# A hybrid SSM and RG-LRU encoder layer on 8 cores: the recurrence's convolution one channel pair earlier with a third buffer, and the order of the own tiles written out anew

## The edit

The convolution buffers of an own tile rotate over three places (`gen` 8, 10, 6, then 8 again), pair 1 is projected, convolved and written ahead of the rounds, pairs 2 and 3 one round earlier than before. The loops over the rounds are replaced by written-out orders on TensorE, ScalarE and VectorE. The same operations are issued, but for the places; the orders of the output norm (`first_wo_norm`, `wo_norm`) and of the FFN down with the next tile's start (`ffn_down`) are also rearranged on the three engines, and the events that free the weight slots are moved with them.

```diff
-    def xcf2(p):
+    def xcf2(ti, p):
+        if MODES[ti] == "F":
+            return two_at({0: 8, 1: 10, 2: 6, 3: 8}[p])
         return two_at(8 + 2 * (p % 2))
...
     def lx_gens(ti, p):
+        if MODES[ti] == "F" and p >= 2:
+            return ("lx_hc", ti, 0) if p == 3 else ("xb_fn", ti, pairs(ti)[4 if ti == F0 else 3][1])
...
# TensorE, own_tile
             z_chunk(ti, 0, 1, zk1, zw1, 2)
-            to_tokens(ti, 0, ssd_at())
             z_chunk(ti, 1, 1, zk1, zw1, 3)
+            lx_pair(ti, 1, lw, 0)
             z_chunk(ti, 2, 1, zk1, zw1, 2)
+            to_tokens(ti, 1, ssd_at())
             z_chunk(ti, 3, 1, zk1, zw1, 3)
...
+            ri(ti, 0)
             to_tokens(ti, 3, ssd_at())
+            ri(ti, 1)
             ly_pair(ti, 0, yw, 1)
+            lk, lw = weights(ti, "lx", 1)
             gates(ti, 0, gw, 0)
             y_diag(ti, 0)
-            for r in range(3):
-                if r == 1:
-                    lk, lw = weights(ti, "lx", 1)
-                lx_pair(ti, r + 1, lw, 0)
-                state_in(ti, r)
-                front(ti, r + 1)
-                ly_pair(ti, r + 1, yw, 1)
-                gates(ti, r + 1, gw, 0)
-                y_off(ti, r + 1)
-                y_T(ti, r)
-                ri(ti, 2 * r + 3)
-                ri(ti, 2 * r + 2)
-                y_diag(ti, r + 1)
-            state_in(ti, 3)
+            lx_pair(ti, 2, lw, 0)
+            state_in(ti, 0)
+            front(ti, 1)
+            ly_pair(ti, 1, yw, 1)
+            gates(ti, 1, gw, 0)
+            ri(ti, 2)
+            ri(ti, 3)
+            y_off(ti, 1)
+            y_T(ti, 0)
+            y_diag(ti, 1)
+            lx_pair(ti, 3, lw, 0)
+            state_in(ti, 1)
+            ly_pair(ti, 2, yw, 1)
+            gates(ti, 2, gw, 0)
+            front(ti, 2)
...
+            ri(ti, 6)
+            ri(ti, 7)
+            y_off(ti, 3)
+            y_T(ti, 2)
+            y_diag(ti, 3)
             gates(ti, 4, w2, 0)
             gates(ti, 5, w2, 1)
+            state_in(ti, 3)
...
# ScalarE, own_tile (before: lru_exps r, lx_in r+1, state_out, y_square, y_r,
# seg_exps r+1, lx_cast r+1, ly_out, gates_out, y_T_out, lru_gates r+1)
+            lx_cast(ti, 0)
+            lx_in(ti, 1)
...
+            lru_exps(ti, 0)
+            lx_in(ti, 2)
+            seg_exps(ti, 1)
+            state_out(ti, 0)
+            y_square(ti, 0)
+            y_r(ti, 0)
+            lx_cast(ti, 1)
+            ly_out(ti, 1)
+            gates_out(ti, 1)
+            lru_gates(ti, 1)
+            y_T_out(ti, 0)
+            lx_cast(ti, 2)
+            y_square(ti, 1)
+            lx_in(ti, 3)
+            y_r(ti, 1)
+            lru_exps(ti, 1)
+            ly_out(ti, 2)
+            state_out(ti, 1)
+            gates_out(ti, 2)
+            seg_exps(ti, 2)
+            lru_gates(ti, 2)
+            y_T_out(ti, 1)
+            lru_exps(ti, 2)
+            seg_exps(ti, 3)
+            y_square(ti, 2)
+            lx_cast(ti, 3)
+            y_r(ti, 2)
+            ly_out(ti, 3)
+            state_out(ti, 2)
+            gates_out(ti, 3)
+            lru_gates(ti, 3)
...
# VectorE, own_tile (before, per round: y_sum, lru_ix, y_gate, state, cb_out r+1, lru_b,
# lx_conv r+1, y_norm, lru_scan, xs_decay r+1, lru_keep, mix_weights r+1, y_scale r+1, lru_y)
+            lx_conv(ti, 1)
             y_scale(ti, 0)
...
+            y_sum(ti, 0)
+            y_gate(ti, 0)
+            lru_ix(ti, 0)
+            state(ti, 0)
+            lru_b(ti, 0)
+            cb_out(ti, 1)
+            lx_conv(ti, 2)
+            mix_weights(ti, 1)
+            lru_scan(ti, 0)
+            y_norm(ti, 0)
+            y_scale(ti, 1)
+            y_sum(ti, 1)
+            y_gate(ti, 1)
+            lru_keep(ti, 0)
+            lru_y(ti, 0)
+            xs_decay(ti, 1)
+            lru_ix(ti, 1)
+            lx_conv(ti, 3)
+            state(ti, 1)
+            lru_b(ti, 1)
...
# ScalarE, wo_norm
             wo_out(ti, 0)
-            wo_r(ti, 0)
             wo_out(ti, 1)
+            wo_r(ti, 0)
+            wo_r(ti, 1)
             wo_out(ti, 2)
-            wo_r(ti, 1)
             norm_in(2, ti, 0)
-            wo_out(ti, 3)
             norm_r(2, ti, (0,))
...
```

More of the change, by code:

```diff
@@ L825, in down_block, with xb_own @@
             tally.same(("w_free", k), ("dn", ti, h, kb, j))
+        def xb_own(ti, i, w):
+            normalised(ti)
+            xb_pair(ti, i, w)
         def ffn_down(ti):
@@ L844, in ffn_down @@
                 norm_T(1, nx, 1, 5)
+                down_block(ti, 0, 1)
+                kb, wb = weights(nx, "xb", 2)
                 norm_T(1, nx, 2, 6)
                 norm_T(1, nx, 3, 7)
-                down_block(ti, 0, 1)
+                xb_own(nx, 0, wb)
+                kx, wx = weights(nx, "xb", 0)
                 dt_in(nx, 6)
-                kb, wb = weights(nx, "xb", 2)
-                xb_pair(nx, 0, wb)
                 down_block(ti, 0, 2)
+                xb_own(nx, 1, wb)
                 decays(nx, 4)
[L853 to L857, removed]
+                xb_own(nx, 2, wx)
                 sums(nx, 6)
                 ky, wy = weights(nx, "xb", 1)
-                xb_pair(nx, 4, wy)
-                xb_pair(nx, 3, wx)
+                tally.same(("w_free", kb), ("xb", nx, XB_PAIRS[1][0]))
+                xb_own(nx, 3, wx)
+                down_block(ti, 1, 0)
                 tally.same(("w_free", kx), ("xb", nx, XB_PAIRS[3][0]))
+                xb_own(nx, 4, wy)
+                xb_own(nx, 5, wy)
                 down_block(ti, 1, 1)
-                xb_pair(nx, 5, wy)
                 tally.same(("w_free", ky), ("xb", nx, XB_PAIRS[5][0]))
@@ L871, in ffn_down @@
             xb_pair(nx, 1, wb)
+            kx, wx = weights(nx, "xb", 0)
             decays(nx, 6)
-            tally.same(("w_free", kb), ("xb", nx, XB_PAIRS[1][0]))
             down_block(ti, 0, 1)
-            kx, wx = weights(nx, "xb", 0)
+            sums(nx, 4)
             xb_pair(nx, 2, wx)
[L877 to L880, removed]
             xb_pair(nx, 3, wx)
             tally.same(("w_free", kx), ("xb", nx, XB_PAIRS[3][0]))
+            ky, wy = weights(nx, "xb", 1)
+            down_block(ti, 0, 2)
+            xb_pair(nx, 4, wy)
+            tally.same(("w_free", kb), ("xb", nx, XB_PAIRS[1][0]))
             down_block(ti, 1, 0)
             xb_pair(nx, 5, wy)
+            down_block(ti, 1, 1)
             tally.same(("w_free", ky), ("xb", nx, XB_PAIRS[5][0]))
-            down_block(ti, 1, 1)
             first_front(nx)
@@ L922, in own_tile @@
             if ti == F0:
                 y_T(ti - 1, 3)
-            ri(ti, 1)
-            ri(ti, 0)
             to_tokens(ti, 2, ssd_at())
             y_off(ti, 0)
+            tally.same(("w_free", lk), ("lx", ti, 2))
+            gk, gw = weights(ti, "mg", 0)
+            ri(ti, 0)
             to_tokens(ti, 3, ssd_at())
-            yk, yw = weights(ti, "ly", 0)
+            ri(ti, 1)
             ly_pair(ti, 0, yw, 1)
-            gk, gw = weights(ti, "mg", 0)
+            lk, lw = weights(ti, "lx", 1)
@@ L954, in own_tile @@
-            state_in(ti, 3)
-            k2, w2 = weights(ti, "mg", 2)
+            lx_pair(ti, 2, lw, 0)
+            tally.same(("w_free", lk), ("lx", ti, 4))
+            state_in(ti, 0)
+            front(ti, 1)
+            ly_pair(ti, 1, yw, 1)
+            gates(ti, 1, gw, 0)
+            tally.same(("w_free", gk), after("mg", ti, 1))
+            ri(ti, 2)
+            ri(ti, 3)
+            y_off(ti, 1)
+            tally.same(("w_free", yk), after("ly", ti, 3))
+            y_T(ti, 0)
@@ new lines, in own_tile @@
+            yk, yw = weights(ti, "ly", 1)
+            y_diag(ti, 1)
+            lx_pair(ti, 3, lw, 0)
+            state_in(ti, 1)
+            gk, gw = weights(ti, "mg", 1)
+            ly_pair(ti, 2, yw, 1)
+            gates(ti, 2, gw, 0)
+            front(ti, 2)
+            k2, w2 = weights(ti, "mg", 2)
+            k3, w3 = weights(ti, "mg", 3)
+            ri(ti, 4)
+            y_off(ti, 2)
+            tally.same(("w_free", gk), after("mg", ti, 2))
+            y_T(ti, 1)
+            ri(ti, 5)
@@ L956, in own_tile @@
+            tally.same(("w_free", yk), after("ly", ti, 5))
+            y_diag(ti, 2)
+            state_in(ti, 2)
+            front(ti, 3)
+            ly_pair(ti, 3, yw, 1)
+            gates(ti, 3, gw, 0)
+            ri(ti, 6)
+            ri(ti, 7)
+            tally.same(("w_free", lk), ("lx", ti, 6))
+            y_off(ti, 3)
+            y_T(ti, 2)
+            y_diag(ti, 3)
             gates(ti, 4, w2, 0)
             gates(ti, 5, w2, 1)
+            state_in(ti, 3)
             tally.same(("w_free", k2), after("mg", ti, 5))
-            k3, w3 = weights(ti, "mg", 3)
+            ssd_k[0] = 2
@@ L960, in own_tile @@
+            tally.same(("w_free", gk), after("mg", ti, 3))
             gates(ti, 6, w3, 2)
-            ssd_k[0] = 2
             y_T(ti, 3)
             gates(ti, 7, w3, 0)
```

(141 more changed lines are left out.)

132 lines of the change are left out of this document (40 added, 92 removed).

## The computation

```python
h = rmsnorm(x, mix_pre_norm)
u = h @ w_in                              # split: z | x,B,C | dt | ly | lx | gates
# SSD branch (Mamba-2, chunked)
xbc = silu(causal_dwconv(u_xbc, conv_w, conv_b));  dt = softplus(u_dt + dt_bias)
y = ssd_chunked(xh, dt, a, bm, cm) + d_skip * xh
y_a = group_rmsnorm(y * silu(u_z)) * norm_w
# recurrent branch (RG-LRU)
gate = gelu(u_y);  xc = causal_dwconv(u_x, lru_conv_w, lru_conv_b)      # 4 taps
r = sigmoid(block_diag(xc, wr) + br);  i = sigmoid(block_diag(xc, wi) + bi)
a = exp(-8 * r * softplus(-lam));  bx = sqrt(1 - a**2) * i * xc
h_t = a_t * h_{t-1} + bx_t;  y_b = h * gate
# merge and FFN
m = sigmoid(g_a) * (y_a @ P_a) + sigmoid(g_b) * (y_b @ P_b)
x = x + rmsnorm(m @ w_out)
x = x + rmsnorm((gelu(conv3(h2 @ w_up_gate)) * conv3(h2 @ w_up_val)) @ w_down)
```

## Baseline

| what | value |
|---|---|
| time, median of 3 runs | 1710.93 us (1710.81 to 1714.06) |
| the profiled execution's own time | 1707.01 us |
| its span, slowest core (core 4) | 1705.5 us |
| spans of the 8 cores | 1697.4 to 1705.5 us |
| mean granted TensorE clock, by core | 0.951 to 0.956 |
| TensorE matmul busy | 1464.5 us (86%) |
| VectorE busy | 1220.0 us (72%) |
| ScalarE busy | 1117.7 us (66%) |
| ScalarE table loads | 109, 1283 ns each |
| chain that ended last | PE 60%, ACT 14%, DVE 12%, issue 11% |

### Its profile

How to read it: one execution, slowest core, us unless ns; L and a number is a source line. 1 busy time by engine, 2 the same in 40 slices (tenths; PEclk the granted TensorE clock), 3 DMA queues, 4 the chain that set the end, 5 groups by cost and what they waited for, 6 DMA issues and landing times.

```text
span 1705.5 us, 26622 instructions; the slowest of 8 cores (1697.4 to 1705.5 us)
## 1 busy us (share of the span) xinstructions
PE 1464.5 (86%) x8850; PEld 774.0 (45%) x8850; DVE 1220.0 (72%) x1766; ACT 1117.7 (66%) x1988; POOL 200.9 (12%) x258
## 2 busy tenths in 40 slices
PE   3685949479889798999799999988999999799998
PEld 1342424234445477544445444444554444446443
DVE  1889898997695567466966875589578566975862
ACT  3689897987893565448945764599267447954652
POOL 6003110100000023100000340000023200000340
PEclk9878888798999999999999999999999999999999
DMA  9999999999425324244254333422643334243442
GB/s 182 153 232 124 140 112 136 106 126 174 120 75 180 117 100 144 105 173 149 72 174 151 148 148 124 173 99 100 207 155 123 141 141 149 74 160 137 148 149 99
DMA packets 79947, 235.36 MB, mean 138 GB/s; under 512 B 5442, under 2 KB 51778, under 8 KB 60484
## 3 DMA queue, kind: packets, MB, share of 16 engines
q1 hardware_dynamic: 31828, 194.56, 33.4%
q0 software_dynamic: 47984, 39.10, 21.9%
HBM read 259.10 MB, written 47.19 MB: 180 GB/s over the span
## 4 chain that ended last, share of the span: by engine, by line
PE 60%; ACT 14%; DVE 12%; issue 11%; DMA 2%; POOL 1%; DVEq 0%; ACTq 0%; POOLq 0%
PE ps_pair L402 36%; PE ps_pair L822 7%; ACT s_gen L1020 5%; DVE s_gen L1608 4%; PE ps_pair L647 3%; PE ps_pair L761 3%; PE ps_pair L500 3%; ACT L1020 2%; DMA s_slot<-w_in 2%; ACT s_regA L1020 2%; ACT s_ya_tok L1020 2%; DVE s_h_tok L1608 1%; PE ps_pair L837 1%; DVE s_ybuf L1605 1%; DVE s_gen L1750 1%
## 5 line engine op out<-in xcount | busy, mean ns | idle before, releaser
L1608 DVE SCALAR_TENSOR_TENSOR s_gen<-ps_pair,s_cvec,s_gen 128x510 f32<-128x510 f32 (+3 forms) x690 | 465.5, 741 | 97.0 <-ACT s_edge L1020 91.3
L402 PE MATMUL ps_pair<-s_regB,s_slot 128*128 128x512 bf16 (+2 forms) x1968 | 411.4, 366 | 22.7 <-DVE s_gen L1608 8.8
L402 PE MATMUL ps_pair<-s_hT,s_slot 128*128 128x512 bf16 (+2 forms) x1552 | 331.9, 368 | 23.4 <-DVE s_gen L1608 5.4
L1020 ACT ACTIVATE s_gen<-ps_pair,s_cvec 128x512 f32<-128x512 f32 x294 | 212.0, 772 | 200.1 <-PE ps_pair L402 155.0
L402 PEld LDWEIGHTS ps_pair<-s_regB,s_slot 128*128 128x128 bf16 x1968 | 189.6, 98 | 227.9 <-issue 29.9
L402 PEld LDWEIGHTS ps_pair<-s_hT,s_slot 128*128 128x128 bf16 x1552 | 147.8, 98 | 188.8 <-issue 36.6
L2257 POOL TENSOR_TENSOR s_regA<-s_gen 128x512 bf16<-128x512 f32 x96 | 124.8, 1300 | 733.9 <-ACT s_gen L1020 731.4
L1020 ACT ACT_TABLE_LOAD x109 | 139.8, 1283 | 31.0 <-POOL s_cst L2332 11.7
L822 PE MATMUL ps_pair<-s_slot,s_regA 128*128 128x512 bf16 x672 | 153.7, 389 | 2.9 <-POOL s_regA L2257 2.9
L1020 ACT ACTIVATE s_ya_tok<-ps_pair 128x512 bf16<-128x512 f32 (+2 forms) x49 | 36.5, 744 | 181.3 <-PE ps_pair L647 132.0
L1020 ACT ACTIVATE s_gen<-s_gen 128x512 f32<-128x512 f32 (+1 forms) x144 | 112.5, 781 | 18.3 <-DVE s_gen L1608 13.7
(11 more groups left out here) (222 smaller groups left out, 2148.0 us busy)
## 6 DMA issues: line engine op xcount, KB each, us to landing
s_slot<-wscr SPq DMA_DIRECT2D x145, 1024.0 KB, 6.8
s_x_tok<-x SPq DMA_DIRECT2D x36, 512.0 KB, 10.6
wscr<-w_up POOLq DMA_DIRECT2D x12, 1024.0 KB, 100.9
out<-s_x_tok SPq DMA_DIRECT2D x16, 512.0 KB, 2.8
wscr<-w_down POOLq DMA_DIRECT2D x6, 1024.0 KB, 121.0
s_slot<-w_in POOLq DMA_DIRECT2D x4, 1024.0 KB, 32.2
wscr<-w_in POOLq DMA_DIRECT2D x4, 1024.0 KB, 56.7
wscr<-w_in POOLq DMA_DIRECT2D x8, 512.0 KB, 121.8
```

Source lines behind the costliest of these rows:

```text
L402: mm = pe.do.matmul(out, w[:, kc, co:co + 128], act_T[:, kc, cs], start=(kc == 0), stop=(kc == 7))
L1020: return act.do.activation(out=out, in_=in_, func=func, **kw)
L1608: return dve.do.scalar_tensor_tensor(out=out, in0=a, scalar=s, in1=b, op0=op0, op1=op1)
```

## Expected

VectorE was taken to pace the rounds, ScalarE close behind. Per own tile +3.6 us later start, -4.0 for taps, some -1 of VectorE idle: about -1.4, over four tiles -5.6, giving 1705.5 us, between 1694 and 1714.

## On the chip

Slower: a run takes 0.52% more time than it did.

The changed kernel takes 1721.6 us (median of 6) against 1711.7 us (median of 6) on the same chips; the ratio is 1.0052, 95% interval 1.0035 to 1.0070. It is slower by 0.5%, where 1705.5 us had been forecast, and outside the range. In some executions of either kernel the cores of one die run at a lower granted clock and the time is several per cent longer; the two medians of 6 hold one such run each, the ratios and the times of the experiments none. The profiled execution took 1716.37 us, with a span of 1714.8 us (core 5).

A forecast was written before the change was run, and what follows sets the result against it.

The forecast's parts named there:

- The pace of the rounds: Own tile's rounds: VectorE sets the pace, ScalarE follows closely; moving pair 1's taps out gives 4.0 us back per tile.
- The cost ahead of the rounds: Ahead of an own tile's rounds, where TensorE is full: pair 1's projection makes the rounds start about 3.6 us later.
- What VectorE's idle time would give back: Own tile's rounds: some 1 of the 2.8 us that VectorE idles is won, as its order follows what arrives.
- The added table load: Round 2 on ScalarE: an exp between two tanh groups may cost one more table load of 1.28 us.
- The norm and the FFN down: Rearranged output norm and FFN down: counted as zero, as TensorE is nearly full there and the pieces are the same.
- The strongest way to the other side: Rounds: ScalarE becomes the limit and cannot use its idle time; tiles end about 2 us later, 1720 us with a norm slip.
- A slower kernel: Whole kernel: slower by over 0.2%, chance 0.24.

The follow-up runs named there:

- The own tile's part alone: Kernel before with three buffers, pair 1 ahead and written-out rounds, output norm and FFN down in the old order: 1722.45 and 1725.70 us against 1711.5 us.

## Review

### Why the prediction was wrong

The prediction said: an own tile pays 3.6 us ahead of the rounds, because pair 1's projection moves into a stretch where TensorE is full, and gets 4.0 us back in the rounds, because VectorE sets their pace and pair 1's three taps leave them. Its two windows of the last tile, 1405 to 1440 and 1440 to 1512 us, are not the two stages: the rounds run from 1434.95 to 1515.30 us. Cut there, the readings stand: TensorE is busy 27.54 of 27.78 us ahead of the rounds, and in them VectorE 75.86 and ScalarE 74.13 of 80.35.

**The pace of the rounds, the step that failed.** Rounds with VectorE busy 75.7 and ScalarE 75.2 of 80.0 us were read as VectorE's. They are held by two engines at once. With only the taps left out, VectorE had 4.03 us less to do per tile, and the rounds of tiles 2 to 4 took 80.1, 81.2 and 81.0 us instead of 80.1, 80.3 and 80.3 (tile 2 at a granted clock of 1.00 as before, the other two at 0.96), the kernel 0.9993 of its time (0.9981 to 1.0005). With only ScalarE relieved, by 9.3 us of busy time (31 table loads fewer in the kernel), they took 80.6, 80.0 and 79.9 us and the kernel 0.9992 (0.9981 to 1.0003). Each relief alone is worth next to nothing, since the other engine needs the same time: without the taps ScalarE waits as long as before, 3.5 us in tile 2, and VectorE waits for ScalarE instead. What relieving both would bring in the old order was not measured. The new order relieves both, ScalarE by less, and what came back was nearer to ScalarE's share. In the last tile VectorE had 3.8 and ScalarE 1.2 us less to do and the rounds were 1.75 us shorter; with one table load fewer as well ScalarE had 2.3 us less and they were 2.5 us shorter. In tile 2 ScalarE's 1.5 us gave 0.8 and, with the load gone too, its 2.6 us gave 1.0. The Trainium skill, "Perfetto Trace Analysis", section "Identifying the Most-Contended Engine", advises to optimize the engine with the highest occupancy first; by that rule VectorE, 0.5 us ahead of ScalarE, would have been the one to relieve. The trace gave nothing for it, so the measurement decides: a lead of 0.5 us over the next engine is no limit of its own.

**The cost ahead of the rounds** was right in kind and too small. With 16 products added at that place and nothing else, it grew by 3.4 to 3.5 us per tile and the rounds took up none of it; the kernel took 1.0107 of its time. In the changed kernel the stretch grew by 5.6, 4.8 and 4.1 us in tiles 2 to 4: 3.45 for the projection, the rest from new waits, 1.21 us for the B tokens in tile 2 and 0.57 us for ScalarE in tile 3 the longest. In tile 1 it did not grow (37.4 to 36.8 us); there TensorE had stood idle for 4.3 of the 44.6 us between its first product of this stage and the rounds, so the projection found room.

**The main cause of the measured outcome** follows from the two: the lead pays its cost in full in three of the four own tiles and gets little back, because ScalarE needs the rounds' time as much as VectorE does. With the taps left out and the 16 products added together, in the old order, the kernel took 1.0065 (1.0041 to 1.0089) of its time; the real change has 13.9 us more ahead of the rounds and 2.9 us less in them, where 16 had been forecast from the taps. In tile 3 the changed rounds also met a lower clock, 0.94 to 0.96 on average on all eight cores where it had been 1.00: on four cores they took 78.9 to 79.1 us, on the other four 80.6 to 80.9, no less than the 80.3 to 80.4 before. What sets the two groups apart was not looked into. The own tile's part alone took 1722.45 and 1725.70 us against 1711.5.

**What VectorE's idle time would give back**, 1 us per tile by the prediction, went the other way. VectorE's waits of 0.3 us or more in the rounds of the last tile, without the first one for round 0's products, in the changed kernel and then in the kernel before:

```profile
1454.36 1.23 DVE L1657 TENSOR_TENSOR s_gen<-s_gen 128x1024 f32<-128x1024 f32 x1 [0.85 <-ACT s_gen L1050]
...
1491.91 0.69 DVE L1657 TENSOR_TENSOR s_ybuf<-s_ybuf,ps_pair 128x512 f32<-128x512 f32 x1 [0.34 <-PE ps_pair L591]
...
1508.11 1.29 DVE L1657 TENSOR_TENSOR s_ybuf<-ps_pair,s_exb 128x512 f32<-128x512 f32 x2 [0.81 <-PE ps_pair L577]
...
1516.81 1.28 DVE L1657 TENSOR_TENSOR s_ssm_state<-s_ssm_state,ps_pair 128x512 f32<-128x512 f32 x2 [1.48 <-PE ps_pair L568]
```
```profile
1443.07 1.23 DVE L1605 TENSOR_TENSOR s_gen<-s_gen 128x1024 f32<-128x1024 f32 x1 [0.84 <-ACT s_gen L1020]
...
1509.23 1.41 DVE L1608 SCALAR_TENSOR_TENSOR s_ya_tok<-s_ybuf,s_stat,s_rowb 128x512 bf16<-128x512 f32 x2 [0.82 <-ACT s_stat L1020]
```

They add to 3.5 us, against 1.7, both on ScalarE, in the kernel before. Three of the four are now for TensorE. The two longest of these, 0.81 and 1.48 us, are for the last chunk's `y_off` and `state_in` products, which stand later in the new order. That the new order, and not the buffers, makes these waits was not tried by itself.

**The added table load** was foreseen, and the load is there. Taken away with the order kept, it shortened the rounds of the four tiles by 2.5 us in sum, and the kernel still took 1.0055 (1.0030 to 1.0079) of its time before. It is a part of the loss at most, not what decided.

**The norm and the FFN down, counted as zero,** are a gain of 0.4%: alone they took 0.9960 (0.9944 to 0.9975) of the time. In tiles 2 and 3 the FFN down became 3.3 and 5.0 us shorter: TensorE's waits of 1.40 and 1.44 us are gone, and with them the lower clock behind, so that it is busy 1.9 and 3.6 us less for the same products. ScalarE also makes two table loads fewer in each. This is an error of the sum in the other direction; without it the change would have been slower still. In tile 1 the same rearrangement costs 3.5 us, and the output norm and FFN up of all tiles together have 3.1 us more in the changed kernel.

**The merge** was not in the sum and costs 4.2 us. In tile 1, 2.1 of them stand at the merged rows, for which TensorE waits 4.39 us instead of 2.33. What makes them late was not tried.

**The strongest way to the other side** was named well: ScalarE a limit, with its start late and little taken off it, and 1720 us. Its own terms (3.6 us later, 1.4 us less work, a load of 1.28 us) add to 3.5 us a tile and not to the 2 us written there, which is 14 us over four tiles. That the measured 1721.6 us lies close to its 1720 is in part luck, as the gain of the norm and the FFN down is in it. A slower kernel was rated too low, at 0.24, though the rows had ScalarE within 1.5 us of VectorE.

### What to carry to other kernels

Before work is taken off the engine with the highest busy share, compare the next one in the same stretch: if the two are within the size of the gain, leave each one's work out by itself in a run of its own, and expect something only of relieving both. Work moved out of a balanced loop into a prologue is paid at the prologue's full engine first; price that end with an experiment that adds only the cost. Split a change that reorders several stages by stage, as halves of opposite sign can hide in one small number: here 0.4% of gain stood beside the loss.

### What the runs showed of the hardware

A short wait of TensorE can cost more than itself. In the kernel before, 1.44 us of waiting and 3 us of narrow fp32 products were followed by 9.3 us at a granted clock of 0.74, and 32 products took 9.40 us instead of 7.07; with the wait gone the same products ran at 1.00. The cost is not fixed: in tiles 2 and 3 of the kernel before all eight cores waited 1.40 to 1.46 us at this place, and TensorE was busy in that stage for 65.9 us in one case at a mean granted clock of 1.00, for 67.5 to 67.6 us in nine at 0.98, and for 68.9 to 69.2 us in six at 0.95. The changed kernel, without the wait, took 65.6 to 65.7 us at 1.00. With each pair moved one round ahead in the loop's old order, TensorE waited 5.6 us ahead of the rounds, and the 8 us behind that wait had 0.65. The Trainium skill, "TensorE: Matmul & The Clock Gate", section "Part 1: The HAM clock gate", describes a clock that drops to half when the engine has been less busy; the rows agree in kind.

A switch of ScalarE's table took 1.28 us, and the next instruction began at once: the load at 1484.76 us was followed by an exp at 1486.05. The Trainium skill, "ScalarE: Activation LUTs", section "What ACT_TABLE_LOAD costs", adds a drain of about 1.38 us to the load; no such gap stands in these rows, and the measurement decides.
